# The relative biases of the first layer: one head of four moved from VectorE to GpSimd

## What was changed

Three of the four heads stay with VectorE. The fourth is built by GpSimd: for each edge a product of the signs and the step into a scratch tile (384 columns of `y`, which nothing else uses at that time), and a sum of the scratch tile and the bias, each behind a wait for the instruction before. A new semaphore counts GpSimd's instructions; ScalarE waits for GpSimd's product as well as for VectorE before it writes a buffer of signs again, and VectorE waits for the last sum before the masked scores. VectorE writes the first value of the four biases after the steps instead of before them. Two semaphores that count sums by TensorE in the second block become one (not shown).

```diff
@@ -503,6 +503,7 @@
         setup_done = sem("setup_done")
         rope_step = sem("rope_step")
         edge_step = sem("edge_step")
+        edge_last_head = sem("edge_last_head")
         mla_load = sem("mla_load")
         dve_chain = sem("dve_chain")
         act_chain = sem("act_chain")
...
@@ -616,7 +617,7 @@
 
         def EDGE_DONE(e, hd):
 
-            return 4 * (e + 1) + hd + 1
+            return hd + 1 if e < 0 else DIFF_H + (DIFF_H - 1) * e + hd + 1
 
         block = ctx.enter_context(nc.Block())
 
...
@@ -806,6 +807,15 @@
             pool.memset(eps2, EPS2)
             pool.memset(eps1, EPS)
             pool.memset(ones[:, :], 1.0).then_inc(setup_done, 1)
+            hd, step = DIFF_H - 1, y_t[:, 256:640]
+            pool.wait_ge(edge_step, DIFF_H)
+            for e in range(NEDGE):
+                pool.wait_ge(setup_done, e + 2)
+                if e > 0:
+                    pool.wait_ge(edge_last_head, 2 * e)
+                pool.tensor_scalar(step, side[e % len(side)], delta[:, e, hd:hd + 1], None, ALU.mult).then_inc(edge_last_head, 1)
+                pool.wait_ge(edge_last_head, 2 * e + 1)
+                pool.tensor_tensor(bias[:, hd, :], bias[:, hd, :], step, ALU.add).then_inc(edge_last_head, 1)
 
         @block.tensor
         def _(pe):
...
@@ -1849,7 +1859,11 @@
 
                     a, _ = CAT["t5_step"]
                     for e in range(first, end):
-                        act.wait_ge(edge_step, max(1, EDGE_DONE(e - len(side), DIFF_H - 1)))
+                        if e < len(side):
+                            act.wait_ge(edge_step, 1)
+                        else:
+                            act.wait_ge(edge_step, EDGE_DONE(e - len(side), DIFF_H - 2))
+                            act.wait_ge(edge_last_head, 2 * (e - len(side)) + 1)
                         act.activation(side[e % len(side)], rel, ACT.Sign, bias=consts[:, a + e:a + e + 1]).then_inc(setup_done, 1)
 
                 def evict(first, end):
...
@@ -2446,18 +2460,18 @@
             middle = rope_m[:, 0:DIFF_H]
             link(tt(middle, rb_all[:, 15, :], rb_all[:, EDGE_BUCKETS[-1], :], ALU.add))
             link(ts(middle, middle, 0.5, None, ALU.mult))
-            for hd in range(DIFF_H):
-                ts(bias[:, hd, :], C("chunk_mask"), middle[:, hd:hd + 1], None, ALU.add).then_inc(edge_step, 1)
             for e, b in enumerate(EDGE_BUCKETS):
                 before = 15 if e == 0 else EDGE_BUCKETS[e - 1]
                 ins = tt(delta[:, e, :], rb_all[:, b, :], rb_all[:, before, :], ALU.subtract)
             link(ins)
             link(ts(delta_t, delta_t, 0.5, None, ALU.mult))
+            for hd in range(DIFF_H):
+                ts(bias[:, hd, :], C("chunk_mask"), middle[:, hd:hd + 1], None, ALU.add).then_inc(edge_step, 1)
 
             def edges(first, end):
                 for e in range(first, end):
                     dve.wait_ge(setup_done, e + 2)
-                    for hd in range(DIFF_H):
+                    for hd in range(DIFF_H - 1):
                         dve.wait_ge(edge_step, EDGE_DONE(e - 1, hd))
                         stt(bias[:, hd, :], side[e % len(side)], delta[:, e, hd:hd + 1], bias[:, hd, :], ALU.mult, ALU.add).then_inc(edge_step, 1)
 
...
@@ -2604,7 +2618,8 @@
                     edges(26, 28)
                     stick_argument()
                     edges(28, NEDGE)
-                    dve.wait_ge(edge_step, EDGE_DONE(NEDGE - 1, DIFF_H - 1))
+                    dve.wait_ge(edge_step, EDGE_DONE(NEDGE - 1, DIFF_H - 2))
+                    dve.wait_ge(edge_last_head, 2 * NEDGE)
                     diff_masked(0)
                     diff_masked(1)
                     diff_lambda()
```

More of the change, by code:

```diff
@@ L476, in program @@
         conv_done, conv_act, sq_ready = sem("conv_done"), sem("conv_act"), sem("sq_ready")
-        l2_mm, l2_log, l2_inv, l2_done = sem("l2_mm"), sem("l2_log"), sem("l2_inv"), sem("l2_done")
+        sums_mm, l2_log, l2_inv, l2_done = sem("sums_mm"), sem("l2_log"), sem("l2_inv"), sem("l2_done")
         s_taken = sem("s_taken")
@@ L480, in program @@
         qn_ready, qT2_mm, qT2_ev = sem("qn_ready"), sem("qT2_mm"), sem("qT2_ev")
-        decay_dve, decay_act, gc_mm = (sem(n) for n in ("decay_dve", "decay_act", "gc_mm"))
+        decay_dve, decay_act = (sem(n) for n in ("decay_dve", "decay_act"))
         kk_mm, row_in, row_mm, dec_arg, dec_exp, u_init, t_mm, t_ev = (sem(n) for n in (
@@ L1360, in head_sums @@
                     pe.wait_ge(l2_log, c)
-                mm(ps[:, max(c, 3), 0:LT], ones[:, :], cacc[:, c, :], True, True).then_inc(l2_mm, 1)
+                mm(ps[:, max(c, 3), 0:LT], ones[:, :], cacc[:, c, :], True, True).then_inc(sums_mm, 1)
             def meta_quarters(b, w, n):
@@ L1381, in decay_sums @@
                         mm(ps[:, 3, t * 8 + d * 4:t * 8 + d * 4 + 4], C("tri_le" if d == 0 else "tri_ge"), g3[:, t, d * 4:d * 4 + 4], True, True)
-                mm(ps[:, 3, 24:48], ones[:, :], g_t, True, True).then_inc(gc_mm, 1)
+                mm(ps[:, 3, 24:48], ones[:, :], g_t, True, True).then_inc(sums_mm, 1)
             def decay_rows(n):
@@ L2186, in log_sums @@
             def log_sums(c):
-                act.wait_ge(l2_mm, c + 1)
+                act.wait_ge(sums_mm, c + 2)
                 act.activation(cacc[:, c, :], ps[:, max(c, 3), 0:LT], ACT.Ln, bias=eps2).then_inc(l2_log, 1)
@@ L2994, in _ @@
             dve.tensor_copy(tB[:, 0:1], g_t[:, 0:1]).then_inc(decay_dve, 1)
-            dve.wait_ge(gc_mm, 1)
+            dve.wait_ge(sums_mm, 1)
             link(dve.tensor_copy(gcl, ps[:, 3, 0:48]))
```

## What the kernel has to compute

```python
def diff_mixer(u, positions, rel_bias, lq1, lk1, lq2, lk2, subln, lam_init):
    ...
    def block(n, q1, q2):
        mask = chunk_mask(n, S)
        pos_blk = lax.dynamic_slice_in_dim(positions, n * Q_BLOCK, Q_BLOCK, axis=1)
        rel = positions[:, None, :] - pos_blk[:, :, None]
        bias = jnp.moveaxis(rel_bias[t5_bucket(rel)], -1, 1).astype(jnp.float32)

        def attn_map(qq, kk):
            s = jnp.einsum('bhqd,bhkd->bhqk', qq, kk).astype(jnp.float32) * scale + bias
            return jax.nn.softmax(jnp.where(mask, s, NEG_INF), axis=-1)

        a = attn_map(q1, k[0]) - lam * attn_map(q2, k[1])
        return jnp.einsum('bhqk,bhkd->bhqd', a.astype(v.dtype), v)
```

## The kernel as it stood

| | |
|---|---|
| time, median of 3 runs | 1669.74 us (1669.59 to 1672.88) |
| the profiled execution: time | 1674.81 us |
| the profiled execution: span | 1672.7 us |
| TensorE matmul (PE), busy | 1553.2 us (93%), 9621 instructions |
| VectorE (DVE), busy | 802.3 us (48%), 1710 instructions |
| ScalarE (ACT), busy | 552.7 us (33%), 1015 instructions |
| GpSimd (POOL), busy | 0.5 us (0%), 7 instructions |

### One profiled run, no edit

How to read it: one execution, slowest core, us unless ns; L and a number is a source line. 1 busy time by engine, 2 the same in 40 slices (tenths; PEclk the granted TensorE clock), 3 DMA queues, 4 the chain that set the end, 5 groups by cost and what they waited for, 6 DMA issues and landing times.

```text
span 1672.7 us, 23773 instructions
## 1 busy us (share of the span) xinstructions
PE 1553.2 (93%) x9621; PEld 1123.7 (67%) x9623; DVE 802.3 (48%) x1710; ACT 552.7 (33%) x1015; POOL 0.5 (0%) x7
## 2 busy tenths in 40 slices
PE   7977999999799899999989989978999989799999
PEld 5856655444377765444537667968999974498997
DVE  6896721111235672110125367684655646655454
ACT  3444211111124531111113355333443421644444
POOL 0000000000000000000000000000000000000000
PEclk9997999999999999999999998999999999999999
DMA  9531579999951357999992000208245534013552
GB/s 325 186 126 27 197 309 429 428 429 427 342 214 51 134 197 308 428 429 427 430 358 92 0 1 2 104 1 302 102 151 201 193 122 167 22 41 112 201 201 75
DMA packets 83728, 346.65 MB, mean 207 GB/s; under 512 B 8240, under 2 KB 15280, under 8 KB 71360
## 3 DMA queue, kind: packets, MB, share of 16 engines
q1 hardware_dynamic: 76272, 338.28, 51.7%
q10 hardware_dynamic: 7376, 7.26, 1.4%
HBM read 344.48 MB, written 1.05 MB: 207 GB/s over the span
## 4 chain that ended last, share of the span: by engine, by line
PE 42%; DVE 4%; ACT 2%; DMA 1%; issue 1%; DVEq 0%; ACTq 0%
PE ps L813 40%; DVE ring L2401 2%; DMA ring<-in_w_ff 1%; PE ps L1317 1%; DVE ring L2407 0%; DVE arena L2896 0%; ACT ring L2182 0%; DVE ring L2404 0%; DVE small L2898 0%; PE ps L1541 0%; DVE arena L2404 0%; DVE ring_r L2401 0%; DVE arena L2401 0%; ACT ring L2184 0%; ACT y_r L1784 0%
## 5 line engine op out<-in xcount | busy, mean ns | idle before, releaser
L813 PE MATMUL ps<-ring,arena 128*64 128x512 f32 (+6 forms) x1728 | 378.5, 574 | 26.4 <-DMA ring<-in_w_up 13.5
L813 PEld LDWEIGHTS ps<-ring,arena 128*64 128x64 f32 (+2 forms) x1728 | 137.6, 141 | 249.9 <-issue 242.8
L813 PE MATMUL ps<-arena_r,ring_r 128*128 128x272 f32 (+1 forms) x896 | 256.5, 286 | 0.0
L1784 ACT ACTIVATE arena<-ps 128x512 f32<-128x512 f32 (+7 forms) x161 | 73.4, 480 | 393.4 <-PE ps L813 196.5
L813 PEld LDWEIGHTS ps<-arena_r,ring_r 128*128 128x128 f32 x896 | 169.3, 189 | 0.0
L813 PE MATMUL ps<-arena_r,y_r 128*128 128x272 f32 (+1 forms) x560 | 158.2, 288 | 8.2 <-DVE h_r L2401 4.3
L813 PE MATMUL ps<-h_r,y_r 128*128 128x272 f32 (+1 forms) x528 | 151.1, 286 | 0.0
L2407 DVE SCALAR_TENSOR_TENSOR arena<-arena,small,ps 128x512 f32<-128x512 f32 x16 | 12.0, 748 | 228.2 <-PE ps L813 228.2
L813 PE MATMUL ps<-arena_r,ff_hi_r 128*128 128x272 f32 (+1 forms) x576 | 119.7, 290 | 1.4 <-DVE hT L2401 1.4
L813 PEld LDWEIGHTS ps<-arena_r,y_r 128*128 128x128 f32 x560 | 105.4, 190 | 10.4 <-DVE h_r L2401 5.1
L2401 DVE TENSOR_TENSOR ring_r<-ring,y_r 128x1024 fp32r<-128x1024 f32 x74 | 88.9, 1222 | 44.6 <-ACT y_r L1784 44.6
(11 more groups left out here) (329 smaller groups left out, 2249.0 us busy)
## 6 DMA issues: line engine op xcount, KB each, us to landing
ring<-in_w_down SPq DMA_DIRECT2D x32, 2048.0 KB, 13.3
ring<-in_w_gate SPq DMA_DIRECT2D x32, 2048.0 KB, 16.1
ring<-in_w_up SPq DMA_DIRECT2D x32, 2048.0 KB, 17.2
ring<-in_w_ff SPq DMA_DIRECT2D x32, 2048.0 KB, 9.2
ring<-in_w_in SPq DMA_DIRECT2D x8, 2048.0 KB, 19.0
ring<-in_w_in_ab SPq DMA_DIRECT2D x5, 2048.0 KB, 12.9
ring<-in_w_o SPq DMA_DIRECT2D x4, 2048.0 KB, 10.4
ring<-in_ple_gate SPq DMA_DIRECT2D x4, 2048.0 KB, 7.9
```

What stands on the lines that cost most here:

```text
L813: return pe.matmul(o, lhsT, rhs, start=a, stop=z)
L1784: return act.activation(o, i, ACT.Copy, scale=scale)
```

## A guess before measuring

It took VectorE and GpSimd taking turns as the limit: 30 times 1.5 us, less 16.0 us saved and some 17 us alongside, delays the bias about 12 us. Most reaches the end: 1680 us, between 1667 and 1697.

## Measured

New time over old: 1.0073, so slower.

The kernel after takes 1682.18 us (1681.0 to 1684.72, median of 6 runs) against 1669.66 us before (6 runs): a ratio of 1.0073, with a 95% interval of 1.0061 to 1.0086, so it is 0.7% slower. The profiled executions are 9.2 us apart (1684.01 us after, 1674.81 us before).

What follows compares the result with a forecast made beforehand.

Steps and rivals of the forecast that it cites:

- Its mechanism: First layer's attention: VectorE and GpSimd likelier take turns than work side by side, as both read the same memory.
- What the freed time is worth: First layer's attention: a freed VectorE starts the stick chain only 1.6 us sooner; the rest of 16.0 us becomes waiting.
- That the engines take turns: While the bias is built: held likelier than overlap, because both engines read two full tiles from the same memory.
- The delay of about 12 us: End of the bias: 30 edges of 1.5 us, less 16.0 us saved and some 17 us run beside VectorE's other work.
- its 17 us: GpSimd time running beside VectorE's other work and waits, which are 26.6 us of the 90.7 us stretch.
- That most of it reaches the end: From the end of the bias to the kernel's end: most of the about 12 us delay is passed on.

## Review

### Why the prediction was right

The prediction gave 1680 us, slower, between 1667 and 1697 us; measured were 1682.18 us against 1669.66 us. Its mechanism was right; the delay it added up and the path by which the delay reaches the end were not, and that its number came out so near is in part luck.

The main cause: GpSimd's products and sums hold up VectorE's instructions that read both their inputs from SBUF, the additions above all. The 60 instructions of GpSimd lengthen VectorE's work by 27.5 us (814.0 us busy, against 786.5 us for the same 1680 instructions with GpSimd's taken out), 22.0 us of it in the 90 additions (70.5 against 48.5 us) and the rest in smaller instructions. The 30 additions taken from VectorE were worth 15.8 us (802.3 - 786.5). The balance is the 11.7 us by which VectorE is busy longer than before. Per edge, GpSimd costs VectorE 27.5/30 = 0.92 us to save it 0.53 us.

That it is not the waits, GpSimd's writing or the shared tiles, two runs show. With GpSimd filling memory behind the same waits, the kernel took 1668.4 us, and no addition was longer than 618 ns. With VectorE left as it was and the products and sums done by GpSimd on tiles of its own, it took 1695.28 us, 24.7 us above the kernel before, and VectorE was busy for 27.8 us longer. That it is GpSimd's reading of SBUF, and not its computing, fits these runs, but no run told the two apart. The Trainium skill, page "SBUF — State Buffer", section "Who interferes with whom" (the section that the prediction names under another page title), says that a VectorE instruction with two inputs in SBUF contends with a GpSimd instruction that reads SBUF, and not with one that only writes. The trace agrees: additions of up to 1.36 us beside products and sums, at most 0.62 us beside fills.

Point by point:

- **What the freed time is worth.** The prediction held that TensorE is ahead, so that a VectorE relieved of the 16.0 us could bring the stick chain (the stick-breaking attention: TensorE's scores, VectorE's masking, TensorE's sums) forward by only 1.6 us, for about 1668 us. With GpSimd's work simply left out, the kernel took 1668.2 us, 2.4 us less than the kernel before (the interval goes from 0 to 4.7 us); TensorE's gap before the stick sums shrank from 2.69 to 1.14 us, by 1.55 us, and VectorE waited 5.24 us for the stick scores. What it left out is the clock: behind the shorter gap the sums took 3.58 us instead of 5.25 us (below).
- **That the engines take turns.** It was given as the likelier case, which no row of before could show. It was so, though not for whole instructions. The reason given, that both read two full tiles, does not fit GpSimd's product, which reads one tile and a step per partition: it holds an addition up for only about 0.33 us of its 1.35 us, the sum for about 0.74 us of its 1.05 us.
- **The delay of about 12 us.** The prediction put the end of the bias 12 us late: 30 edges of 1.5 us (45 us), less 16.0 us saved and 17 us beside VectorE's other work and waits. The bias was ready 8.0 us late (the masked scores behind it start at 120.26 us instead of 112.27 us). GpSimd's edge, put at 1.2 to 1.8 us from its fills, took 2.47 us, and it held VectorE for 0.92 us on average. That the estimate comes to the same, (45 - 17)/30 = 0.93 us, is luck: its 17 us were to cover VectorE's waits too, and what these took up came on top. VectorE is busy 11.6 us longer between the first addition and the masked scores (94.41 against 82.80 us), but idle 3.4 us less (4.48 against 7.86 us), and it starts 0.2 us sooner.
- **That most of it reaches the end.** The end is late by more than these 8.0 us, but not by way of the end of the bias: behind it VectorE still waits 2.11 us for TensorE. The delay reaches TensorE earlier, at the transposes of the latent attention and at the stick sums. At the first transposes after the attention TensorE is 9.05 us late (150.69 us against 141.64 us), and the spans end 9.3 us apart (1682.0 against 1672.7 us). The 9.05 us come in four parts: 1.9 us because TensorE, without a gap there before, waits for VectorE and starts those transposes at 39.19 us instead of 37.32 us (the gap is 3.48 us, but TensorE came there 1.6 us sooner than in the execution profiled before); 1.7 us because it then runs at a lower clock (5.77 us instead of 4.11 us); 4.7 us because VectorE takes up the stick scores 8.2 us late, where TensorE is 3.5 us late with them; and 0.9 us because the stick sums run at a lower clock (6.12 us instead of 5.25 us). So the lower clock behind longer gaps, which the prediction did not count, makes 2.5 of the 9.05 us. The medians differ by 12.5 us (10.2 to 14.4 by the interval), more than the 9.2 us of the two executions profiled, of which the one before lies 5.2 us above its median and the one after 1.8 us above; the traces explain the 9.2 us, and the rest is not assigned to a cause. The kernel before spread over 1665.5 to 1675.0 us in 19 runs.

### What to carry to other kernels

An idle GpSimd is not free capacity beside a VectorE whose instructions read two tiles from SBUF: here each pair of a product and a sum of 384 columns cost VectorE 0.92 us to spare it 0.53 us. Before moving work there, look at what VectorE runs at that time; beside instructions with an input in PSUM, or a maximum over one tile, the same GpSimd instructions cost nothing here, while scalings and copies from SBUF to SBUF were held up too (0.22 us became 1.00 us). Fills cost the additions nothing and VectorE 1.0 us in all, most of it in two copies. And ask first what the freed engine would wait for next: here even a free fourth head was worth about 2 us of the 16.0 us saved.

### What the runs showed of the hardware

GpSimd's product of one tile and a scalar per partition is slower than its sum of two tiles: 1.24 to 1.36 us in most cases against 0.99 to 1.05 us for 384 columns, while a fill of 512 columns took 0.525 us. Here a fill's time said little of what an arithmetic instruction of GpSimd takes.

VectorE holds GpSimd up as well. The product after a wait of 8.29 us for its signs starts during a VectorE instruction of 1536 columns that reads two tiles from SBUF (VectorE, then GpSimd, kernel after):

```profile
107.16 1.76 DVE L2421 SCALAR_TENSOR_TENSOR arena<-arena 128x1536 f32<-128x1536 f32 x1 [1.41 <-ACT arena L1936]
```

```profile
107.73 2.30 POOL L816 TENSOR_SCALAR y<-arena,edge_t 128x384 f32<-128x384 f32 x1 [8.29 <-ACT arena L1867]
```

It takes 2.30 us: until VectorE's instruction ends at 108.92 us, and then 1.11 us.

In these runs a gap of 1.14 us ahead of the stick sums cost no clock, gaps of 2.69 and 7.34 us there did. The granted clock (PEclk, third value from the right; before it stand the length and the busy times of PE, PEld, DVE, ACT and POOL) from the start of the stick sums to their end, before, after, and with GpSimd's work taken out (the last stretch takes in the first 0.10 us of the next matmuls):

```profile
100.80:106.05 5.25, 5.25 (x16) 3.51 (x17) 4.18 (x8) 0.00 (x0) 0.00 (x0) 0.67 1.05 404
```

```profile
108.97:115.09 6.12, 6.12 (x16) 4.03 (x17) 5.26 (x6) 0.00 (x0) 4.51 (x4) 0.57 0.37 149
```

```profile
98.52:102.20 3.68, 3.68 (x17) 2.62 (x18) 3.12 (x6) 0.00 (x0) 0.00 (x0) 1.00 0.93 321
```

Behind a gap of 1.14 us the sums stayed at 2.4 GHz (1.00) and took 3.58 us (98.52 to 102.10 us); behind 2.69 and 7.34 us they ran in part at 1.2 GHz (0.67 and 0.57 on average) and took 5.25 and 6.12 us. With the fills the gap was 1.14 us as well, and the sums took 3.58 us at 1.00, too.
